# Routing from token-layout scores and raw rows, with a fifth expert prefetched, in a two-layer diffusion backbone

## The edit

The scores are computed with tokens on partitions: VectorE takes the reciprocal of the root mean square as a column for each token tile (r_col), scales the transposed logits by it and adds the shift's part of the logits, and ScalarE applies the sigmoid. The rows stored to DRAM are the residual stream itself, transposed and multiplied by r_col only. The norm's gain and the modulation are applied when the gathered rows are copied out of PSUM (rows_scaled), in eight instructions with a scalar per partition. The features that the shared expert needs are normalised later, two chunks in each of the units 7 to 10. Counting the experts' extra blocks and building their lists moves from before the first unit to the units 1 to 6. All four ring slots are loaded before the routing, and a fifth expert goes to the place of the staged rows and of a new tile (fifth_down), behind the second gather. The first two gathers fetch 128 rows each with no test of the flag. The modulation tiles of the later units have other homes, two in turn where there were three, and their loads stand at other places in the order.

```diff
-        shift_col = sb("shift_col", [128, 1])
+        fifth_down = sb("fifth_down", [128, 2 * D])
+        r_col = sb("r_col", [128, TT])
+        shift_row = sb("shift_row", [128, E])
...
-        AT = (12288, AW, AW + 4096, 0, 4096, 8192)
-        mod_tile = [home.rearrange("p (j d) -> p j d", j=4) for home in [ring[:, at:at + 4 * D] for at in AT] + [work[:, 0:4 * D]]]
+        AT = (12288, AW, AW + 4096)
+        BEHIND_CONV = 2 * (T + 2 * PAD) + DC * T + 4 * T
+        mod_tile = [home.rearrange("p (j d) -> p j d", j=4) for home in [ring[:, at:at + 4 * D] for at in AT] +
+                    [work[:, at:at + 4 * D] for at in (0, 4 * D, BEHIND_CONV)]]
...
+        def up_ap(s):
+            return work[:, 0:UP] if s == FIFTH else slot_ap(s)[:, 0:UP]
+
+        def down_ap(s):
+            return fifth_down[:, :] if s == FIFTH else slot_ap(s)[:, UP:SLOT]
...
+        ONCE = RING
+
         def slot_of(u):
-            return (3, 2, 0, 1)[u % RING]
+            return FIFTH if u == ONCE else (2, 0, 1, 3)[(u if u < ONCE else u - 1) % RING]
 
         def loads_of(u):
-            return u // RING + 1
-
-        LOADS = E // RING
+            return 1 if u <= ONCE else (u - 1) // RING + 1
...
         def unit_home(u):
             if u < EARLY:
-                return (0, 0, u // 2 + 1) if u % 2 == 0 else (6, 1, u // 2 + 1)
+                return (0, 0, u // 2 + 1) if u % 2 == 0 else (3, 1, u // 2 + 1)
             if u < LATE:
                 n = 1 + (u - EARLY) % 2
-                return n, n, (u - EARLY) // 2 + 1 + (EARLY // 2 if n == 1 else 0)
-            n = (u - LATE) % 3
-            return 3 + n, n, (u - LATE) // 3 + 1 + (EARLY // 2, (EARLY + LATE - EARLY) // 2, (LATE - EARLY) // 2)[n]
-
+                return n if u < WO_UNITS else 2 + n, n, (u - EARLY) // 2 + 1 + (EARLY // 2 if n == 1 else 0)
+            n = (u - LATE) % 2
+            return (0, 5)[n], n, (u - LATE) // 2 + 1 + (EARLY // 2, LATE // 2)[n]
+
+        HEAD = 11
+        FIRST_ROWS = HEAD - DC // 2
...
-                for u in range(RING):
-                    if i == 0 and u == 2:
-                        sp.wait_ge(wo_ps, DC)
-                    if u == RING - 1:
-                        sp.wait_ge(hd_out, 64 * (i + 1))
-                    expert(ds(u, 1), slot_of(u), w_in[slot_of(u)])
-
-                def refill_up(u, s):
-                    sp.wait_ge(m["up_ps"], u - 3)
+                sp.wait_ge(xg_in[1], 16 + i * 8 * E)
+                expert(ds(ONCE, 1), FIFTH, w_in[FIFTH])
+
+                def refill_up(u, s, back=4):
+                    sp.wait_ge(m["up_ps"], u - back + 1)
                     expert_up(ds(u, 1), s, w_in[s])
 
-                def refill_down(u, s):
-                    sp.wait_ge(m["dn_ps"], u - 3)
+                def refill_down(u, s, back=4):
+                    sp.wait_ge(m["dn_ps"], u - back + 1)
                     expert_down(ds(u, 1), s, w_in[s])
 
-                refill_up(4, slot_of(4))
-                with nc.sync.Fori(0, (E - 8) // 4) as g:
+                for u in range(ONCE, 2 * RING):
+                    refill_up(u + 1, slot_of(u + 1), 5)
+                    if u > ONCE:
+                        refill_down(u, slot_of(u), 5)
+                refill_up(9, slot_of(9))
+                refill_down(8, slot_of(8), 5)
...
+            sp.wait_ge(o_ps, NPAIR)
+            load_unit(WO_UNITS)
+            load_unit(WO_UNITS + 1)
+            sp.wait_ge(modt_used, WO_UNITS)
+            load_first(0, 0)
+            load_unit(WO_UNITS + 2)
+            load_first(0, 3)
+            load_router(0)
+            for u in range(WO_UNITS + 3, LATE):
                 load_unit(u)
-            sp.wait_ge(o_ps, NPAIR)
-            load_router(0)
-            sp.wait_ge(modt_used, LATE)
+            sp.wait_ge(wo_ps, DC)
+            load_first(0, 1)
+            load_first(0, 2)
             load_moe(0)
...
             sp.wait_ge(glu_ps, DC)
-            for u in range(LATE, UNITS):
+            load_unit(LATE)
+            load_first(1, 1)
+            load_first(1, 2)
+            sp.wait_ge(cv_rdy, DC)
+            for u in range(LATE + 1, UNITS):
                 load_unit(u)
             sp.wait_ge(pw2_ps, DC)
             sp.wait_ge(modt_used, UNITS)
+            load_first(1, 0)
+            load_first(1, 3)
             load_moe(1)
...
-            def norm_half(i):
-                src, dst = JOBS[(J_FFN0, J_FFN1)[i]][0:2]
-                pool.wait_ge(spread_rdy, i + 1)
-                for c in POOL_CHUNKS:
-                    nc.gpsimd.tensor_tensor(dst(c), src(c), spread_sb, ALU.mult).then_inc(pool_mul, 1)
-
             def moe(i):
                 m = M[i]
                 router_gain(i)
-                norm_half(i)
                 pool.wait_ge(posk_rdy, i + 1)
...
-                gather(0, 0, xg_in[0])
-                gather(1, 1, xg_in[1])
+                nc.gpsimd.tensor_tensor(tick[0:1, 8 * i + 1:8 * i + 2], zero[0:1, 0:1], zero[0:1, 0:1], ALU.add)
+                for u in range(2):
+                    pool.indirect_dma_start(out=xg[u], out_offset=None, in_=h_rows[i],
+                                            in_offset=bass.IndirectOffsetOnAxis(ap=idx[:, u:u + 1], axis=0),
+                                            bounds_check=T - 1, oob_is_err=False).then_inc(xg_in[u], 16)
...
-            def router_scores(i):
-                j = (J_FFN0, J_FFN1)[i]
-                src, dst, w, sc, sh, fn = JOBS[j]
-                nc.scalar.preload_act_table(ACT.Sigmoid)
-                a.wait_ge(spread_ps, i + 1)
-                A(spread_sb, bank(7), ACT.Copy).then_inc(spread_rdy, 1)
-                a.wait_ge(logit_mul, i + 1)
-                A(scoreT, scoreT, ACT.Sigmoid, bias=shift_col[:, 0:1]).then_inc(scoreT_rdy, 1)
-                for c in APPLY_ORDER:
-                    if c in POOL_CHUNKS:
-                        a.wait_ge(pool_mul, len(POOL_CHUNKS) * i + c + 1)
-                    else:
-                        a.wait_ge(nrm_mul, dve_muls(j) + c - DVE_CHUNKS[0] + 1)
...
+            def scale_shift(j, c):
+                src, dst, w, sc, sh, fn = JOBS[j]
+                a.wait_ge(nrm_mul, 8 * j + c + 1)
+                A(dst(c), dst(c), fn, bias=sh(c), scale=sc(c)).then_inc(nrm_out, 1)
+
             def moe(i):
                 m = M[i]
+                nc.scalar.preload_act_table(ACT.Sigmoid)
+                a.wait_ge(z_rdy, i + 1)
+                A(score, score, ACT.Sigmoid).then_inc(score_rdy, 1)
...
-                    A(acc[:, t, :], bank(1 if t % 2 == 0 else 4, 2), ACT.Copy).then_inc(hrow_sb, 1)
+                    A(acc[:, t, :], bank(1 if t % 2 == 0 else 4, 2), ACT.Copy, scale=r_col[:, t:t + 1]).then_inc(hrow_sb, 1)
...
+                for u in range(2, HEAD):
+                    either(u, lambda big: silu(u, 1, u % 2, big))
+                    either(u - 1, lambda big: store(u - 1, 32 * ((u - 1) // 2), (u - 1) % 2, big))
+                    if u >= FIRST_ROWS:
+                        for c in range(2 * (u - FIRST_ROWS), 2 * (u - FIRST_ROWS) + 2):
+                            scale_shift((J_FFN0, J_FFN1)[i], c)
...
-            def router_norm(i):
+            def router_scores(i):
+                j = (J_FFN0, J_FFN1)[i]
                 router_shift(i)
                 logits(i, range(DC - 1))
-                mean((J_FFN0, J_FFN1)[i], DC - 1, lambda: logits(i, range(DC - 1, DC)))
-                for q in range(4):
-                    last = mm(bank(7)[:, q * T // 4:(q + 1) * T // 4], ident[:, 32 * q:32 * q + 1].to_broadcast([128, 128]), rs[:, 0:T // 4],
-                              start=True, stop=True)
-                last.then_inc(spread_ps, 1)
+                mean(j, DC - 1)
+                logits(i, range(DC - 1, DC))
+                pe.wait_ge(std_rdy, norm_turn(j))
+                tr(bank(6)[:, 0:128], rs[:, 0:128], ident).then_inc(std_ps, 1)
+                pe.wait_ge(scoreT_rdy, i + 1)
+                for jj in range(2):
+                    last = tr(bank(7)[:, 0:TT * E].rearrange("p (q j e) -> p j q e", q=2, j=2)[:, jj], scoreT[:, jj * 128:(jj + 1) * 128], ident)
+                last.then_inc(score_ps, 1)
+
+            def spread_rows(i):
+                j = (J_FFN0, J_FFN1)[i]
+                pe.wait_ge(rows_rdy, i + 1)
+                for t in range(TT):
+                    last = mm(bank(3)[:, t * 128:(t + 1) * 128], r_col[:, t:t + 1].to_broadcast([128, 128]), ident, start=True, stop=True)
+                last.then_inc(bc_rdy, 1)
 
...
-                        last = tr(bank(1 if t % 2 == 0 else 4, 2)[:, c * 128:(c + 1) * 128], hM[:, c, t * 128:(t + 1) * 128], ident)
+                        last = tr(bank(1 if t % 2 == 0 else 4, 2)[:, c * 128:(c + 1) * 128], xT[:, c, t * 128:(t + 1) * 128], ident)
...
-                pe.wait_ge(scoreT_rdy, i + 1)
-                for j in range(2):
```

(151 more changed lines are left out.)

111 lines of the change are left out of this document (59 added, 52 removed).

## What the kernel has to compute

```python
def modulate(h, shift, scale):
    return h * (1 + scale) + shift

def swiglu(x, w1, w3, w2):
    return (jax.nn.silu(x @ w1) * (x @ w3)) @ w2

def moe_ffn(xs, router_w, router_bias, exp_w1, exp_w3, exp_w2, sh_w1, sh_w3, sh_w2):
    # xs (512, 1024); 64 experts of width 256, top 6 of 4 of 8 groups
    scores = jax.nn.sigmoid(xs @ router_w)
    sel = scores + router_bias
    ...
    w = jnp.take_along_axis(scores, idx, axis=1)
    w = w / jnp.sum(w, axis=-1, keepdims=True) * ROUTED_SCALE
    ...
    yg = lax.map(expert_block, (xg, blk_e)).reshape(P, D) * slot_w[:, None]
    routed = jax.ops.segment_sum(yg, slot_tok, num_segments=T + 1)[:T]
    return routed + swiglu(xs, sh_w1, sh_w3, sh_w2)

def reference(...):
    for i in range(DEPTH):                # layer 0: latent attention; layer 1: convolution module
        sh1x, sc1x, g1x, sh2x, sc2x, g2x = split(silu(c) @ mod_w[i] + mod_b[i], 6)
        hx = modulate(rmsnorm(xs, norm_mix_w[i]), sh1x, sc1x)
        out_x = mixer(hx)                 # attention also reads 256 context tokens
        xs = xs + g1x * out_x
        h2x = modulate(rmsnorm(xs, norm_ffn_w[i]), sh2x, sc2x)
        xs = xs + g2x * moe_ffn(h2x, ...)
    return rmsnorm(xs, final_norm_w)
```

## Baseline

| | before |
|---|---|
| median of 3 runs | 2124.32 us |
| profiled execution | 2121.22 us |
| its span | 2119.4 us |
| TensorE busy | 1847.9 us (87%) |
| VectorE busy | 864.2 us (41%) |
| ScalarE busy | 458.9 us (22%) |
| GpSimd busy | 389.3 us (18%) |
| moved by DMA | 625.11 MB, mean 295 GB/s |

### Profiler output for the unedited kernel

The page is one execution under the profiler, slowest core; times in us unless marked ns, Lnnn a source line. Parts: engine busy times, 40 slices in busy tenths (PEclk is TensorE's granted clock), DMA queues, the critical chain, the costliest instruction groups (busy, mean ns, idle before and its releaser), DMA issues.

```text
span 2119.4 us, 30756 instructions
## 1 busy us (share of the span) xinstructions
PE 1847.9 (87%) x9520; PEld 983.2 (46%) x9521; DVE 864.2 (41%) x1525; ACT 458.9 (22%) x823; POOL 389.3 (18%) x577
## 2 busy tenths in 40 slices
PE   5999999886998889887999998877888899988996
PEld 3455555434544444444444443344444444544543
DVE  1556767566322222222116499575222212222226
ACT  4144444221111011111011554330111111111112
POOL 0010000011111111111105388012111111111113
PEclk9999999997999999999999999898999999999998
DMA  9488011357999999999988102257999999999955
GB/s 402 182 335 339 1 40 48 151 218 269 397 410 402 398 394 393 404 399 394 373 357 307 76 1 119 86 243 280 391 405 403 399 395 406 390 406 392 395 185 209
DMA packets 95681, 625.11 MB, mean 295 GB/s; under 512 B 16128, under 2 KB 16256, under 8 KB 57472
## 3 DMA queue, kind: packets, MB, share of 16 engines
q1 hardware_dynamic: 44640, 499.70, 58.7%
q0 software_dynamic: 26112, 79.72, 10.4%
q10 hardware_dynamic: 24864, 44.84, 5.8%
HBM read 563.38 MB, written 76.28 MB: 302 GB/s over the span
## 4 chain that ended last, share of the span: by engine, by line
PE 56%; DMA 26%; DVE 8%; POOL 5%; issue 3%; ACT 2%; SPq 0%; POOLq 0%; ACTq 0%; DVEq 0%
DMA ring<-in 23%; PE PS L1171 10%; PE PS L1165 9%; PE PS L1178 5%; PE PS L1192 4%; PE PS L1203 4%; PE PS L1392 3%; POOL work L649 3%; PE PS L1129 3%; PE PS L1082 3%; PE PS L1053 2%; PE PS L1120 2%; PE PS L1015 2%; PE PS L1092 2%; POOL work L617 2%
## 5 line engine op out<-in xcount | busy, mean ns | idle before, releaser
L1171 PE MATMUL PS<-ring,work 128*64 128x256 f32 x3360 | 420.1, 406 | 112.9 <-DMA ring<-in 91.9
L1171 PEld LDWEIGHTS PS<-ring,work 128*64 128x64 f32 x3360 | 260.7, 146 | 248.4 <-DMA ring<-in 97.8
L1581 DVE TENSOR_TENSOR work<-work,PS 64x256 f32<-64x256 f32 x105 | 44.4, 423 | 524.9 <-ACT work L716 523.0
L1178 PE MATMUL PS<-ring,work 128*64 128x512 f32 x840 | 203.3, 605 | 1.3 <-DVE work L1593 1.2
L1165 PE MATMUL PS<-ring,work 128*128 128x512 f32 x400 | 184.1, 615 | 22.4 <-DMA ring<-in 16.1
L569 POOL COPY col_i<-idx 128x1 int32 (+1 forms) x128 | 23.4, 182 | 799.9 <-PE PS L1203 792.4
L1587 DVE COPY work<-PS 128x1024 f32<-128x1024 f32 x128 | 156.8, 1225 | 16.7 <-PE PS L1203 12.8
L575 POOL DMA_INDIRECT work<-h_rows,col_i x128 | 125.1, 978 | 166.0 <-issue 166.0
L1203 PE MATMUL PS<-cst,work 128*128 128x128 f32 x1040 | 142.4, 281 | 14.0 <-DMA work<-h_rows,col_i 14.0
L716 ACT ACTIVATE work<-PS 64x256 f32<-64x256 f32 x105 | 39.5, 376 | 517.9 <-PE PS L1171 515.6
L1203 PEld LDWEIGHTS PS<-cst,work 128*128 128x128 f32 x1040 | 115.0, 142 | 67.1 <-issue 52.4
(11 more groups left out here) (264 smaller groups left out, 2200.7 us busy)
## 6 DMA issues: line engine op xcount, KB each, us to landing
ring<-in SPq DMA_DIRECT2D x156, 2048.0 KB, 8.6
ring<-in SPq DMA_DIRECT2D x132, 1024.0 KB, 10.8
y_rows<-sq POOLq DMA_DIRECT2D x2, 14336.0 KB, 59.5
y_rows<-work ACTq DMA_DIRECT2D x210, 128.0 KB
ring<-in SPq DMA_DIRECT2D x3, 4096.0 KB, 15.4
y_rows<-work ACTq DMA_DIRECT2D x46, 256.0 KB
ring<-in SPq DMA_DIRECT2D x2, 3072.0 KB, 17.2
work<-in SPq DMA_DIRECT2D x2, 2048.0 KB, 17.0
```

The lines of the kernel that those rows point to most:

```text
L1171: last = mm(bank(6)[64 * q:64 * q + 64, 0:F], lhs(c)[:, 0:64], w13(s)[:, q, c, :], start=(c == 0), stop=(c == DC - 1), tile_position=(0, 6 ...
L1178: last = mm(bank(4)[64 * q:64 * q + 64, :], actT[par][:, kk, 0:64], w2(s)[:, kk, q * 512:(q + 1) * 512], start=(kk == 0), stop=(kk == 1), ...
```

## A guess before measuring

The prediction took transfers to bound both expert stages. Filling empty queue time around routing would keep 11 us in layer 0 and 9 in layer 1, against 1 us of costs: 2124.3 - 20 + 1, about 2105 us, range 2092 to 2121.

## Measured

Slower: a run takes 1.3% more time than it did.

The kernel became slower: 2149.85 us, the median of 4 runs (2143.02 to 2151.19), against 2122.68 us for the kernel before in the same comparison. The ratio is 1.0128, with a 95% interval of 1.0108 to 1.0147, so about 27 us were lost. The profiled execution of the kernel after was the quickest of the four, 2143.02 us with a span of 2141.2 us, so its trace shows 22 of them.

The account below looks back on a forecast made before the run.

Parts of the forecast that it names:

- the prediction's rival: Expert units: scalings plus moved list work make VectorE end last, 0.25 us more for each of 128 units, 2136 us; chance 0.07.
- The size: Copy of gathered rows out of PSUM: 1225 ns becomes eight scalings, estimated near 2 us.
- The fit: Expert units: the eight scalings, near 2 us, fit behind TensorE's second product.
- The cover: Expert units: the longer scalings are covered by the transfers, DMA share 1.01 between 600 and 1000 us.
- The transfers set the end: Both expert stages: transfers, not TensorE, set the end; DMA share 1.01 at 398 GB/s, TensorE busy 342.50 of 400 us.
- The term that followed from it: Behind the second gather: the fifth expert's 3.15 MB load starts in empty queue time, 7.9 us, about 8 a layer.
- The routing's term: Routing: the rows' store leaves the path, counted as 4 us in layer 0 and 2 to 3 us in layer 1.
- The lists and the normalising in the first units: Units 1 to 10: this work falls while slots are refilled; within the 1 us taken for all costs.
- The modulation tiles in two homes: Modulation tiles have two homes for three, with little slack; within the 1 us taken for all costs.

## Review

### Why the prediction was wrong

The prediction was 2105 us, faster; the kernel took 2149.85 us, slower by 27. The slower side stood in it as a rival, at 2136 us and with a chance of 0.07.

**The main cause is the eight scalings.** The gathered rows come out of PSUM in eight instructions of 128 columns, 2.64 us, where one copy of 1024 columns took 1.23. With the scalings replaced by one copy in layer 1 alone (its gain and modulation left out), the kernel took 2119.9 us, 30 less than after, and layer 1's units 600.9 us instead of 625.6. With eight such instructions put into the kernel before in place of its copy, and nothing else changed, it went from 2120.05 to 2160.23 us, 0.31 us for each of 128 units; the prediction's rival had 0.25. So the loss is there with the eight instructions alone and gone from the layer without them.

**The step that failed: that the eight scalings take "near 2 us", that this "fits behind TensorE's second product" and that it "is covered by the transfers".** It failed in all three parts.

- The size. It is 2.64 us, not 2: each of the seven added instructions costs (2.64 - 1.23) / 7 = 0.20 us beyond the columns. The Trainium skill (VectorE: DVE Perf Modes, section "The TRN2 errata") has a row for PSUM to SBUF with 120 cycles for each instruction besides one for each column, at 0.96 GHz, and advises tiles of 512 elements or more. By that row eight of 128 columns would take 2.07 us, an estimate, and one of 1024 would take 1.19, an estimate too. The trace agrees on the large one (1.23) and shows more for the small ones (2.64).
- The fit. The prediction compared the length of the scalings with TensorE's work and left out the time from VectorE's last result to TensorE's next product, which was in the trace of before: 1.28 us after a copy that ended at 1479.44. The loop of a small unit through VectorE was then 3.67 (the unit's up products) + 1.02 (the next rows' transposes) + 0.05 + 1.23 (the copy) + 1.28 = 7.25 us, and that is what the unit took (1473.47 to 1480.72); TensorE's own work in it was 3.67 + 1.02 + 1.87 + 0.37 = 6.93 us. TensorE's sequencer stood at its wait until the copy was done, so there was no room behind the second product at all. With the scalings the same sum is 3.67 + 1.02 + 0.05 + 2.64 + 1.15 = 8.53 us, as measured from 670.07 to 678.60. Small units went from 7.34 us in the mean (four from 1473.47 to 1502.84) to between 8.53 and 8.69.
- The cover. The prediction read it from one window in the middle of layer 0, 600 to 1000 us. In the middle of a layer it was true: the units' own times, small at 8.6 and large at 11.8 us, come out there at 9.3 us in the mean (391.2 / 42), and so does the pace of the transfers with one copy (391.4 / 42). At both ends it failed. The first units find their weights in slots filled ahead, and the last ones run when the loads are over, so there nothing covers the longer loop. The starts of products in layer 1:

| us | unit 0 to unit 12 | unit 12 to unit 54 | unit 54 to the last product |
|---|---|---|---|
| before | 99.6 | 389.6 | 112.1 |
| before, with eight instructions | 109.0 | 393.0 | 121.4 |
| after | 111.2 | 391.2 | 123.1 |
| after, with one copy | 97.5 | 391.4 | 112.0 |

Of the 24.7 us between the last two rows, 13.7 fall into the first 12 units and 11.1 behind unit 54, and nothing between. In layer 0 before and after have 106.0 and 119.6 us, then 382.3 and 377.9, then 116.4 and 123.0: the middle is even shorter after, and the loss lies at the ends again.

**Most of the 1.28 us is the kernel's own doing.** TensorE waits for the rows first and reads the flag and branches afterwards. The load of the flag takes 0.30 us there and the branch 0.21, with gaps around them. Where no flag is read, as in the chain of layer 0's routing shown below, a product starts 0.05 us after VectorE's result (489.02 to 489.07). A kernel that reads the flag ahead of the wait might win most of a microsecond in each small unit whose weights are there; that is an estimate from these records, and no run tried it.

**"The transfers set the end" was right of the middle of a layer before, and no longer held after.** The chain by engine went from 26% DMA to 5%, and from 8% VectorE to 19%. The term that followed from it, 7.9 us a layer for the fifth expert, cannot be seen behind the scalings: the kernel before with eight instructions, with four slots, took 619.2 and 623.4 us from first to last product in its two layers, and the kernel after with its lists ahead of unit 0, with five, took the same. With one copy and the lists ahead, layer 1 took 596.3 us against 601.3 before, at most 5 us of gain where the spread between traces of the same code is 4. Holding the fifth load back until unit 0's first products were done, with one copy in layer 1, cost nothing in layer 0 (624.4 us against 624.7) and 3.2 us in layer 1 (604.1 against 600.9), since the late transfer ran largely in stretches in which the queue was otherwise empty.

**The routing's term was right, and too small.** From the mixer's last product to unit 0's first it went from 49.8 to 42.1 us in layer 0 and from 47.4 to 42.4 in layer 1, 12.7 us in all where 6 to 7 were forecast. Some 2.9 us of it belong to the lists of extra units, which moved behind unit 0: with them put back ahead of it, unit 0 started 1.4 and 1.5 us later. In the chain of layer 0 the rows' store is gone, the list of indices ends last, and the first gather is short:

```profile
483.98 5.04 DVE hT L1692 x24
489.02 0.05 issue
489.07 0.29 PE PS L1282 x2
...
491.15 3.35 DMA work<-h_rows,idx
...
500.50 6.61 PE PS L1206 x32
```

The gather took 3.35 us there against 7.55, most likely since less else was moving: the DMA engines were busy 0.37 of the time between 490 and 500 us, for 0.79 before. The account closes roughly: the kernel before with eight instructions took 2160.2 us, and less 12.7 that makes 2147.5, near the 2149.85 measured.

**The lists and the normalising in the first units** were put at 1 us together with the modulation tiles. The windows of the kernel after show the queue a third empty where VectorE builds the lists in unit 3 (it was full there before, 1.02):

```profile
540.00:560.00 20.00, 15.52 (x100) 8.99 (x100) 13.22 (x40) 1.95 (x4) 2.56 (x6) 0.91 0.66 240
```

Yet with the lists back ahead of unit 0 the units got only 1.3 and 2.2 us shorter in the traces and the kernel took 2142.12 us, 0.28% less by the ratios with intervals that overlap. In the pair of kernels with one copy in layer 1 the same move made layer 0 617.3 us for 624.7 and layer 1 596.3 us for 600.9. It is a side cost of a few microseconds. The normalising was not tried alone.

**The modulation tiles in two homes** cost nothing that the traces show: layer 0's mixer has its last product at 458.4 us against 458.9, and from layer 0's last product to that of layer 1's mixer there are 287.1 us in both.

What stays open: after's median is 7 us above its profiled execution, and no trace was taken of one of the slower ones.

### What to carry to other kernels

When a copy between two engines is made longer, set up the whole loop through that engine, with the time until the other engine goes on (1.2 to 1.3 us here, read between the end of the copy and the next product), and compare it with the loop that sets the pace; the idle share of the engine tells nothing of it. Then look at what stands between a wait and the work that waits: here it was the reading of a flag and a branch, which did not need the rows. A pace read in the middle of a stage does not hold at its ends, where the slots are full or the loads are over. Work per partition that is moved behind a gather is paid once a unit, 65 times a layer here, where it was paid once a layer before. A prefetch into a queue is worth something only while the queue is what the loop waits for, so ask that again with the other parts of the change counted in; and a run that starts it later only tells its worth if the queue has no empty stretch to catch up in.

### What the runs showed of the hardware

Eight instructions of 128 columns from PSUM, each with two scalars read from columns, take 2.64 us back to back, 0.33 each, while the page lists a mean of 402 ns for one: the records overlap, and the sum of busy time (343.3 us for 1040) is the number to use. It does not matter by what they scale: multiplying by one and adding zero took 343.6 us for the same 1040. Eight plain copies were not tried.

TensorE's next product began 0.05 us after VectorE's result where only a wait stood between them, and 1.15 to 1.30 us after it where the sequencer had to load a flag (0.30 us) and branch (0.21 us) first.
